# Keys' and values' products of the sample's caches on VectorE in place of GpSimd

**Trace summary.** How to read it: one execution, slowest core, us unless ns; L and a number is a source line. 1 busy time by engine, 2 the same in 40 slices (tenths; PEclk the granted TensorE clock), 3 DMA queues, 4 the chain that set the end, 5 groups by cost and what they waited for, 6 DMA issues and landing times. The chain is left out here.

```text
span 970.7 us, 18922 instructions
## 1 busy us (share of the span) xinstructions
PE 885.0 (91%) x7009; PEld 865.1 (89%) x7009; DVE 617.4 (64%) x1097; ACT 365.9 (38%) x783; POOL 226.5 (23%) x185
## 2 busy tenths in 40 slices
PE   7699998979999989898998989999988899999991
PEld 6698998969899989898998979899988899999991
DVE  6258947864886589458947864886689733333332
ACT  7234333322433344134324322433444433333442
POOL 2033315220621233123316220531323300000000
PEclk9899999989999989899999999999999999999996
DMA  7534362516254434533462616355445433333324
GB/s 264 141 113 116 106 167 80 151 57 167 89 141 130 132 103 106 138 109 105 105 176 77 153 49 176 107 123 151 128 116 163 141 115 114 113 114 111 116 72 176
DMA packets 206932, 121.57 MB, mean 125 GB/s; under 512 B 7400, under 2 KB 200560, under 8 KB 206320
## 3 DMA queue, kind: packets, MB, share of 16 engines
q1 hardware_dynamic: 202264, 111.20, 41.2%
q0 software_dynamic: 4592, 9.32, 2.9%
HBM read 108.31 MB, written 12.63 MB: 125 GB/s over the span
## 5 line engine op out<-in xcount | busy, mean ns | idle before, releaser
L497 PE MATMUL pj<-mov_hi,w_hi 128*128 128x260 f32 x2048 | 427.4, 290 | 17.7 <-DVE w_lo L970 12.6
L497 PE MATMUL pj<-mov_hi,w_lo 128*128 128x260 f32 x2048 | 417.8, 286 | 5.9 <-issue 5.9
L497 PE MATMUL pj<-mov_lo,w_hi 128*128 128x260 f32 x2048 | 416.9, 286 | 0.0
L497 PEld LDWEIGHTS pj<-mov_hi,w_hi 128*128 128x128 f32 x2048 | 322.2, 192 | 28.0 <-DVE w_lo L970 13.5
L497 PEld LDWEIGHTS pj<-mov_lo,w_hi 128*128 128x128 f32 x2048 | 321.5, 192 | 0.0
L497 PEld LDWEIGHTS pj<-mov_hi,w_lo 128*128 128x128 f32 x2048 | 320.9, 192 | 0.0
L970 DVE TENSOR_TENSOR w_lo<-w_raw,w_hi 128x640 fp32r<-128x640 f32 (+1 forms) x192 | 183.5, 957 | 169.6 <-ACT w_hi L661 168.5
L661 ACT ACTIVATE w_hi<-w_raw 128x640 fp32r<-128x640 f32 (+1 forms) x192 | 148.0, 772 | 299.1 <-PE pj L497 178.6
L917 POOL TENSOR_TENSOR arena<-arena 128x1024 f32<-128x1024 f32 (+2 forms) x24 | 52.2, 2200 | 95.2 <-DMA arena<-in_cache_v_win 95.2
L1017 DVE SCALAR_TENSOR_TENSOR arena<-pj,rstd_bc 128x260 f32<-128x260 f32 (+2 forms) x104 | 36.9, 397 | 54.4 <-PE pj L497 40.0
L893 POOL TENSOR_TENSOR arena<-arena 128x1024 f32<-128x1024 f32 (+2 forms) x24 | 61.1, 2545 | 33.7 <-DMA arena<-row_scratch 33.7
(11 more groups left out here) (155 smaller groups left out, 809.3 us busy)
## 6 DMA issues: line engine op xcount, KB each, us to landing
w_raw<-in_w_in SPq DMA_DIRECT2D x96, 320.0 KB, 3.4
w_raw<-in_w_in SPq DMA_DIRECT2D x48, 384.0 KB, 3.5
w_raw<-in_w_out SPq DMA_DIRECT2D x32, 320.0 KB, 4.3
arena<-in_cache_k_win SPq DMA_DIRECT2D x16, 384.0 KB, 9.6
arena<-in_cache_v_win SPq DMA_DIRECT2D x16, 384.0 KB, 8.3
w_raw<-in_w_out SPq DMA_DIRECT2D x16, 384.0 KB, 4.0
arena<-in_x_prompt SPq DMA_DIRECT2D x4, 1024.0 KB, 8.4
arena<-in_cache_k_win SPq DMA_DIRECT2D x8, 512.0 KB, 7.1
```

Source lines behind the costliest of these rows:

```text
L497: mm = pe.matmul(pj[a][h][:, 0:HT], w, m[:, k, HT * h:HT * h + HT], start=(k == 0 and i == 0), stop=(k == KT - 1 and i == 2))
```

**Timings so far.**

- device time, median of 3: 975.17 us
- span of the profiled execution: 970.7 us
- TensorE busy: 885.0 us (91%)
- VectorE busy: 617.4 us (64%)
- ScalarE busy: 365.9 us (38%)
- GpSimd busy: 226.5 us (23%)
- TensorE waiting for `pt_lo` before its transposes (L502): 22.2 us in 8 waits
- GpSimd, product with the query (L893), 24 times: 61.1 us
- GpSimd, folding add (L897), 24 times: 36.3 us
- GpSimd, product with the probabilities (L917), 24 times: 52.2 us
- granted TensorE clock, 444 to 448, 448 to 452, 452 to 456 us: 1.00, 0.62, 0.95
- VectorE busy in 460 to 480 us: 19.39 of 20 us

**Computes.**

```python
z = einsum('btd,de->bte', rms_norm(x, g), w_in)          # u, gp, q, k, v, ga
for window, d in ((128, 1), (512, 4), (2048, 16)):
    kg = k_all[:, idx]; vg = v_all[:, idx]               # cache rows at distances 0, d, .. window
    s = einsum('bshe,bsnhe->bhsn', q, kg) * scale + bias
    p = exp(s - max(s)); o = einsum('bhsn,bsnhe->bshe', p, vg) / sum(p)
# the three patterns are combined by their softmax denominators
mix = concat([pool_branch * silu(gp), attn * silu(ga)])
y = rms_norm(x + mix @ w_out)
```

**Patch.** GpSimd's nine tensor operations of a pair are gone. VectorE does the product with the query inside `sum_keys`, just ahead of each sum, the sum is over all 64 elements of a head with no folding add, and the products with the probabilities are done by VectorE at `j` = 16 ahead of the two adds. GpSimd keeps its DMA issues and the final product of each pair.

```diff
@@ GpSimd
-                    pool.wait_ge(k_in, 48 * pr + 48)
-                    pool.wait_ge(q_bc_in, 16 * pr + 16)
-                    pool.wait_ge(kn_in, 16 * pr + 16)
-                    for t, r in enumerate(ROWS_T):
-                        pool.tensor_tensor(kv[0:r, t, :], kv[0:r, t, :], q_bc[0:r, :],
-                                           ALU.mult).then_inc(kq_prod, 1)
-                        kt = kv[0:r, t, :].rearrange("p (x e) -> p x e", e=E)
-                        pool.wait_ge(kq_prod, 3 * pr + t + 1)
-                        pool.tensor_tensor(kt[:, :, 0:E // 2], kt[:, :, 0:E // 2],
-                                           kt[:, :, E // 2:E], ALU.add).then_inc(kq_done, 1)
...
-                    pool.wait_ge(v_in, 48 * pr + 48)
-                    pool.wait_ge(vn_in, 16 * pr + 16)
-                    pool.wait_ge(pt_s_c, pr + 1)
-                    for t, r in enumerate(ROWS_T):
-                        vt = kv[0:r, t, :].rearrange("p (bh e) -> p bh e", e=E)
-                        pb_ = pt_s[0:r, 16 * t:16 * t + 16].unsqueeze(2).to_broadcast([r, 16, E])
-                        pool.tensor_tensor(vt, vt, pb_, ALU.mult).then_inc(pv_s, 1)
@@ VectorE, sum_keys (t = 0 and 1 at j == 11, t = 2 at j == 12)
-                dve.wait_ge(kq_done, 3 * pr + t + 1)
+                dve.wait_ge(k_in, 48 * pr + 48)
+                dve.wait_ge(q_bc_in, 16 * pr + 16)
+                dve.wait_ge(kn_in, 16 * pr + 16)
+                dve.tensor_tensor(kv[0:r, t, :], kv[0:r, t, :], q_bc[0:r, :],
+                                  ALU.mult).then_inc(kq_prod, 1)
+                dve.wait_ge(kq_prod, 3 * pr + t + 1)
                 dve.tensor_reduce(sc_s[0:r, 16 * t:16 * t + 16],
-                                  kv[0:r, t, :].rearrange("p (x e) -> p x e", e=E)[:, :, 0:E // 2],
+                                  kv[0:r, t, :].rearrange("p (x e) -> p x e", e=E),
                                   AX_X, ALU.add).then_inc(kq_sum, 1)
@@ VectorE, j == 16
+                            dve.wait_ge(v_in, 48 * pr + 48)
+                            dve.wait_ge(vn_in, 16 * pr + 16)
+                            dve.wait_ge(pt_s_c, pr + 1)
+                            for t, r in enumerate(ROWS_T):
+                                vt = kv[0:r, t, :].rearrange("p (bh e) -> p bh e", e=E)
+                                pb_ = pt_s[0:r, 16 * t:16 * t + 16].unsqueeze(2).to_broadcast(
+                                    [r, 16, E])
+                                dve.tensor_tensor(vt, vt, pb_, ALU.mult).then_inc(pv_s, 1)
                             dve.wait_ge(pv_s, 3 * pr + 3)
```

More of the change, by code:

```diff
@@ L303, in layer_step @@
         k_in, v_in = sem("k_in"), sem("v_in")
-        kq_prod, kq_done = sem("kq_prod"), sem("kq_done")
+        kq_prod = sem("kq_prod")
         kq_sum = sem("kq_sum")
```

**Effect.** Change in run time: +1.2%.

The changed kernel took 987.71 us, the median of 4 runs (983.84 to 993.06), against 974.61 us before (4 runs, 973.75 to 976.53). The ratio is 1.0123 with a 95% interval of 1.0091 to 1.0156: it is slower by 1.2%. The profiled execution spans 982.1 us.

The account below looks back on a forecast made before the run. TensorE was taken as the bound, waiting for VectorE. Stretching removed and work added came to between 0.7 us less and 0.8 us more for each of 8 pairs, so no change, 973 us; range 956 to 988 us.

Parts of the forecast that it names:

- The stretching beside GpSimd: VectorE during GpSimd's products: held up some 10 us a pair, about 6 in the key and 4 in the value products.
- the new work's prices: VectorE, each pair: six products at 1.21 us and three sums each 0.67 us longer, 9.3 us a pair.
- The stall moves by one chunk: After chunk 11 the `pt_lo` wait vanishes; TensorE waits 4 to 5 us at the sample's transposes after chunk 12 instead.
- The clock falls one chunk later: TensorE's clock fall after the `pt_lo` wait, worth some 1.5 us a pair, goes and comes one chunk later.
- The step that failed: VectorE at `j` = 16: 3.6 us added against 4 us of stretching and GpSimd waits; `av_lo` wait stays or shrinks under 1 us.
- between 5.6 us less and 6.4 us more in all: The forecast sum over 8 pairs, each between 0.7 us less and 0.8 us more.
- my strongest way to the other side: Key sums hold scores and next softmax, new wait adds to fallen clock: 1.5 us or more lost a pair, 987 us.

Follow-up runs that it names:

- the second profile: The changed kernel itself, nothing altered, run again beside two other kernels: 987.76 us (4 runs), ratio 1.0134 to the kernel before.

**Why the prediction was wrong.**

**The main cause.** VectorE's new work was put where TensorE's next step hangs on it, so the time that it no longer lost beside GpSimd was paid back in full and more. The key products and longer sums stand ahead of the bias unit and the sample's scores that TensorE needs after chunk 12; the value products stand behind the last probability tile, on the way to `av_lo` (the low half of the sample's weighted values, the last thing TensorE needs from VectorE in a pair). In the first profile of the changed kernel, 11.4 us longer than that of the kernel before, the 8 pairs together gave 0.5 us more up to the sample's transposes, 6.6 us more from there to the product with ones, and 3.3 us more behind the last pair; the remaining 1.0 us lie ahead of the first pair and between pairs. That it is the place of the key work, and not its amount, was shown by moving two products and one sum of each pair to where VectorE stood idle: the same instructions then took 950.50 us, 2.7% under the kernel before. That the value products lie on TensorE's way was shown by leaving them out: 958.88 us against 987.76 us, and the wait for `av_lo`, 16.4 us, was gone. Moved alone, the keys cost 0.63% (0.40 to 0.86), the values 0.69% (0.24 to 1.14), and both together 1.2% (987.71 us); the near sum is in part chance, as either half alone already brings 2.7 to 2.8 us behind the last pair and some 0.5 us in chunks 13 to 17, and the rest of each is in large part the low clock.

**The stretching beside GpSimd: right.** I had read that VectorE is held up while GpSimd computes, and put it at 10 us a pair. The two `k_ll` subtractions went from 4.48 to 1.39 us. Of the new work's prices the product's held, 1.22 us, while a sum over 1024 elements is 0.55 us longer than over 512 and not 0.67, as doubling the half had it. VectorE's busy time was to change hardly at all, since 9.3 us a pair come in; it went from 617.4 to 612.2 us. The Trainium skill's page "SBUF — State Buffer", section "SBUF: two separate sides", says that the two engines contend only for a shared pair of ports, which one instruction holds to its end, and on VectorE's side for instructions with two inputs in SBUF or in a two-port mode. The trace agrees: beside GpSimd's products and folding adds a `w_lo` with two inputs took 2.52 us where 0.82 us is usual, a scaling of 384 elements 1.25 us for 0.42, while a bias unit that reads PSUM took its usual 0.69 us.

**The stall moves by one chunk: right.** I had said that the `pt_lo` wait vanishes, that VectorE is ready for the sample's transposes within 0.5 us of the old moment, and that TensorE waits 4 to 5 us there. From the transposes after chunk 6 to the sample's the way is 33.4 us against 33.3 before: 3.5 us less up to chunk 11, 3.6 us more at chunk 12. The wait was split in two, 2.7 us ahead of the second head's scores and the rest at the transposes. In the four pairs at the full clock they were 3.9 to 4.0 us together; in the others the products between the two waits ran slower and left under 0.3 us of the second, so that the waits measured 21.5 and 5.8 us in all, 3.4 us a pair.

**"The clock falls one chunk later", at some 1.5 us a pair: right in kind, too large in size.** The fall moved behind the new stall, but it did not come in every pair. In the 12 us about the sample's transposes the mean clock was 1.00 in four pairs, 0.86 in two and 0.72 in two in the first profile of the changed kernel; in the second it was 1.00 in two, 0.86 in two and 0.72 in four. Only the pairs at 0.72 took longer in chunks 13 to 17, 26.0 to 27.0 us against 24.7 us: 2.6 us in all in the first profile, 7.2 us in the second, 0.3 and 0.9 us a pair. The way up to the transposes did not get shorter for the old fall that went, since VectorE sets the moment of the transposes with or without it. The waits do not tell the pairs apart: all had the same wait of 2.7 us, and in the first profile the four with the longest second wait, 1.2 to 1.3 us, had no fall. With the key work earlier, and one wait of 0.9 us, the clock stayed at 1.00 in all 8 pairs. The Trainium skill's page "TensorE: Matmul & The Clock Gate", section "What's actually happening", has the clock's share set by how busy the engine has been recently, at one of two levels. The rows agree on the levels, with 0.50 as the lowest; why the same wait came with a fall in one pair and without in another, they leave open.

**The step that failed: at `j` = 16, "3.6 us are added against 4 us of stretching and the waits for GpSimd taken away: about even, and the `av_lo` wait stays or shrinks by under 1 us".** The two sizes were right (3.48 us added, 4.3 us of stretching gone: a `w_lo` and two scalings beside GpSimd went from 2.06, 2.52 and 2.29 us to 0.82, 0.88 and 0.89), but they were set against each other as if time saved early could be spent late. The stretched instructions stood ahead of the last probability tile, the products behind it. VectorE, running ahead, waited 1.07 us for the transposed probabilities and 0.84 us for ScalarE's half of the last tile, and only then began 3.48 us that GpSimd had done beside it. The `av_lo` wait grew from 8.4 to 16.4 us, and with the value products moved alone it was the same 16.4 us (983.73 us against 977.02 us before). TensorE's way from the sample's transposes to the product with ones grew from 24.2 to 24.7 us at the full clock, 4 us over the pairs and not 8, as TensorE's earlier waits for `pt_lo` on this way, 3.0 us in all, went; with the clock's part its mean was 25.1 and 25.6 us in two profiles. The end, to which I had given no term, is longer as well: from the last product with ones to the end of the kernel it is 229.2 us against 225.9 before, with the wait for `mov_lo` up from 2.7 to 5.3 us; without the value products it is 225.8 us. The 4 us at the full clock and the 3.3 us at the end are 7 of the first profile's 11.4 us; most of the others are the low clock's 2.6 us.

**The keys' move reaches the values too.** With the keys alone moved, GpSimd's value products began 0.8 to 4.7 us later in a pair, since the value tiles are loaded into the buffers that the key sums free, and the `av_lo` wait rose to 13.7 us. The prediction had no term for the load. So a return of the value products to GpSimd would not have helped: with the key work earlier, the kernel took 948.34 us with them on GpSimd and 950.50 us with them on VectorE, 0.9746 and 0.9735 of the kernel before run beside each.

**The sum.** Against before, the 8 pairs of the changed kernel's first profile give 28.2 us less up to chunk 11, 28.7 us more at chunk 12, 6.6 us more in chunks 13 to 17, 0.2 us less between pairs and 3.3 us more at the end; in the second profile it is 28.1 us less, 28.6 and 11.2 us more, 1.7 us more and 2.8 us more. I had between 5.6 us less and 6.4 us more in all. The 988 us at the edge of my range, and the 987 us of my strongest way to the other side, named the right time by luck: that way had each pair lose 1.5 us by the key sums, but up to the sample's transposes the key sums cost 0.5 us in all 8 pairs, and the loss lay behind them.

**What stays open.** Why the values moved alone took 976.5 to 989.8 us from run to run was not isolated; its longer runs show the lower mean clock (0.952 to 0.958 against 0.960 to 0.964), and what tips the clock in one pair or run and not in another was not tested. In the one profile of them, a longer run, 7.2 of the 15.9 us over before lay ahead of the sample's transposes, where the low clock was, and are not tied to the `av_lo` wait.

**What to carry to other kernels.**

An in-order engine's saved time can't be added to its spent time: between the two, list what it must wait for, since running ahead ends there, and count only what lies behind the last such wait. When work moves onto the engine that feeds the bottleneck, look first for its idle gaps in the timeline and put the pieces there; here the same instructions were 1.2% slower or 2.7% faster by place alone. When the last reader of a buffer moves later, so does the load behind it.

**What the runs showed of the hardware that was not expected.**

Behind one and the same wait of 2.69 us, the granted clock over the 12 us about the following transposes was 1.00 in four pairs, 0.86 in two and 0.72 in two; in a second profile of the same program 1.00 in two, 0.86 in two and 0.72 in four. The pairs at 0.86 cost nothing, as the low clock fell where TensorE was bound to wait for VectorE anyway; those at 0.72 cost 1.3 to 2.3 us each. Where the only wait was one of 0.9 us the clock did not fall. Between runs of the program it went with 8 us of difference (980.20 us at a mean of 0.968, 988.27 us at 0.952).
